# A ten-unit FFN head in four parts with its own weight layout, x scaled in place, and a third chunk of gates ahead of the first use of the normed channels

## What was changed

The head takes ten units, in four parts over K (chunks 0 to 3, 4 to 6, 7 to 10, 11 to 15), and the order of the transfers is new: the first parts of units come after 8 slots of `w_ada` where they came after 14. The head's weights have a tensor of their own, in which the two halves (gate and up) of a part lie side by side, so one DMA fills a slot where there were two. x is multiplied by the norm's factor in place in `hT`, four chunks ahead of the modulation; all 16 chunks of x are loaded again afterwards, where 10 were. The load of `cbc` and the reloads stand at the end of the head, `cbc` first; the making of `sbc` becomes the first tick, after the first unit past the head, and the later ticks are dealt out differently. In the mixer the gates of chunk 2 are computed ahead of the loop, after the last pool projection.

```diff
-NHEAD = 9
-KCUTS = ((0, 6), (6, 11), (11, 16))
+NHEAD = 10
+KCUTS = ((0, 4), (4, 7), (7, 11), (11, 16))
 HEAD_ORDER = (
-    "a0 a1 a2 a3 a4 a5 a6 a7 a8 a9 a10 a11 a12 a13 "
-    "u0.0 a14 u1.0 a15 u2.0 a16 u3.0 a17 u4.0 a18 a19 u5.0 a20 u6.0 "
-    "a21 u7.0 a22 u8.0 a23 u0.1 a24 u1.1 a25 u2.1 a26 u3.1 a27 a28 "
-    "u4.1 a29 u5.1 a30 u6.1 a31 u7.1 u8.1 u0.2 u1.2 u2.2 u3.2 u4.2 u5.2 "
-    "u6.2 u7.2 u8.2 "
+    "a0 a1 a2 a3 a4 a5 a6 a7 u0.0 u1.0 a8 u2.0 a9 u3.0 "
+    "a10 u4.0 a11 u5.0 u6.0 a12 a13 u0.1 u1.1 a14 u2.1 u3.1 a15 u7.0 "
+    "a16 u4.1 u5.1 a17 u6.1 u7.1 a18 a19 u8.0 u8.1 a20 a21 u0.2 u1.2 "
+    "a22 u2.2 a23 u9.0 a24 u9.1 u3.2 a25 u4.2 a26 u5.2 a27 u6.2 u7.2 "
+    "a28 u8.2 a29 u9.2 a30 a31 u0.3 u1.3 u2.3 u3.3 u4.3 u5.3 u6.3 u7.3 "
+    "u8.3 u9.3 "
...
+        Bsg2 = hview(4224, 2, TOWN, F32)
...
                 while q < q1:
-                    sh = fill_kc(wi[q])
-                    su = fill_kc(wi[NH + q])
-                    tick()
-                    tick()
-                    if q % 2 == 1 and q0 == 0 or q % 2 == 0 and q0 == 32:
+                    sh = fill_kc(wi(q, 0))
+                    su = fill_kc(wi(q, 1))
+                    if q > q_first:
                         tick()
+                        tick()
+                        if q0 == 0 or q % 2 == 0 and q0 == 32 or q % 4 == 0 and q0 == 16:
+                            tick()
                     ffn_evict(q - q0, pair_mm(sh, su, tbs, False), tbs)
+                    if q == q_first:
+                        tick()
                     q += 1
...
-            for d in range(2):
+            for d in range(3):
                 for k in range(2):
                     sl_p[(d, k)] = fill_kc(w_in[24 + 16 * k + d])
-            sl_pool = fill_kc(w_in[16 + 7])
+                if d == 1:
+                    sl_pool = fill_kc(w_in[16 + 7])
...
             pool_mm(7, sl_pool)
             pool_dve(7)
+            sigs.clear()
+            for k in range(2):
+                for hi in range(2):
+                    gate_p(2, k, hi)
+                    sigs.pop(0)()
             for d in range(KC):
                 g = d // 4
-                if d >= 2:
-                    sl_g = g2 if d == 2 else g_fill(d)
+                if d >= 3:
+                    sl_g = g_fill(d)
...
-            return fill_slot([(w1_in[u][:, k0:k1, :], n, P, 0), (w1_in[NH + u][:, k0:k1, :], n, P, n * P)])
+            return fill_slot([(w1_head[u][:, 2 * P * k0:2 * P * k1], 1, 2 * P * n, 0)])
...
+            def x_scale(kc):
+                op_tt(hT[:, kc, :], hT[:, kc, :], rs[:], ALU.mult, [Bh.r(kc), Brs.r(0)], [Bh.r(kc)])
+            def x_mod(kc):
+                op_act(nT[:, kc, :], hT[:, kc, :], AF.Identity,
+                       [Bh.r(kc), Bgs.r(0, kc, kc + 1), Bada.r(0, kc, kc + 1)], [Bn.r(kc)],
+                       bias=adaT[:, kc:kc + 1], scale=gsT[:, kc:kc + 1])
...
+            for kc in range(4):
+                x_scale(kc)
...
-                        rms_apply(0, i // 2, 0, T)
+                        if i // 2 + 4 < KC:
+                            x_scale(i // 2 + 4)
+                        x_mod(i // 2)
...
-                            if y == T and u >= 4:
-                                i = u - 4
-                                S.add("sp", lambda e: e.dma_start(
-                                    out=hT[:, 2 * i:2 * i + 2, :],
-                                    in_=xT[256 * i:256 * i + 256, :].rearrange("(k p) t -> p k t", p=P)),
-                                    writes=[Bh.rr(2 * i, 2 * i + 2)], dma=("xr", i))
...
             S.add("sp", lambda e: e.dma_start(out=cb, in_=cbc), writes=[Btn.rr(0, 2)], dma="cb")
-            op_act(sbc, cb, AF.Silu, [Btn.rr(0, 2)], [SBC_R])
+            for i in range(0, KC, 4):
+                x_reload(i, i + 4, i)
+            def make_sbc():
+                op_act(sbc, cb, AF.Silu, [Btn.rr(0, 2)], [SBC_R])
+            tickq.append(make_sbc)
```

More of the change, by code:

```diff
@@ L158, in build_nc @@
     cbc = nc.dram_tensor("cbc", [P, D], F32, kind="ExternalInput").ap()
-    w1_in = nc.dram_tensor("w1_in", [2 * NH, P, KC, P], F32, kind="ExternalInput").ap()
+    w1_head = nc.dram_tensor("w1_head", [NHEAD, P, 2 * D], F32, kind="ExternalInput").ap()
+    w1_in = nc.dram_tensor("w1_in", [2 * (NH - NHEAD), P, KC, P], F32, kind="ExternalInput").ap()
     w1_out = nc.dram_tensor("w1_out", [KC, P, NH, P], F32, kind="ExternalInput").ap()
@@ L488, in ffn @@
                     q = head()
+                    q_first = q
                 while q < q1:
-                    sh = fill_kc(wi[q])
-                    su = fill_kc(wi[NH + q])
-                    tick()
-                    tick()
-                    if q % 2 == 1 and q0 == 0 or q % 2 == 0 and q0 == 32:
+                    sh = fill_kc(wi(q, 0))
+                    su = fill_kc(wi(q, 1))
+                    if q > q_first:
                         tick()
+                        tick()
+                        if q0 == 0 or q % 2 == 0 and q0 == 32 or q % 4 == 0 and q0 == 16:
+                            tick()
                     ffn_evict(q - q0, pair_mm(sh, su, tbs, False), tbs)
+                    if q == q_first:
+                        tick()
                     q += 1
@@ L753, in sig_place @@
                 i = 2 * d + k
+                if d == 2:
+                    return Bsg2.ap3[:, k, 512 * hi:512 * hi + 512], Bsg2.r(k, 512 * hi, 512 * hi + 512)
                 if d < 2 and i < 3:
@@ L770, in g_fill @@
                 return [fill_kc(w_in[24 + d]), fill_kc(w_in[40 + d])]
-            abs_ = [ab_fill(0), ab_fill(1)]
-            g2 = g_fill(2)
-            abs_.append(ab_fill(2))
+            abs_ = [ab_fill(d) for d in range(3)]
             sigs = []
@@ L882, in head_fill @@
             n = k1 - k0
-            return fill_slot([(w1_in[u][:, k0:k1, :], n, P, 0), (w1_in[NH + u][:, k0:k1, :], n, P, n * P)])
+            return fill_slot([(w1_head[u][:, 2 * P * k0:2 * P * k1], 1, 2 * P * n, 0)])
         def ffn1_head():
             late = []
+            LASTP = len(KCUTS) - 1
             def run_late(keep):
@@ L890, in run_late, with x_reload @@
                     late.pop(0)()
+            def x_scale(kc):
[4 more added lines that the diff above has]
+                       bias=adaT[:, kc:kc + 1], scale=gsT[:, kc:kc + 1])
+            def x_reload(c0, c1, key):
+                S.add("sp", lambda e: e.dma_start(
+                    out=hT[:, c0:c1, :], in_=xT[c0 * P:c1 * P, :].rearrange("(k p) t -> p k t", p=P)),
+                    writes=[Bh.rr(c0, c1)], dma=("xr", key))
+            for kc in range(4):
+                x_scale(kc)
             for item in HEAD_ORDER:
@@ L916, in ffn1_head @@
                             op_act(pa, psum[bk][:, 0:w], AF.Copy, [psr(bk)], [pr])
-                        elif p == 1 or hu == 1:
+                        elif p < LASTP or hu == 1:
                             op_tt(pa, psum[bk][:, 0:w], pa, ALU.add, [psr(bk), pr], [pr])
@@ L922, in ffn1_head @@
                             op_act(tmp[:, ti, 0:w], tmp[:, ti, 0:w], AF.Silu, [Btmp.r(ti, 0, w)], [Btmp.r(ti, 0, w)])
-                    if p == 2:
+                    if p == LASTP:
                         def fin(u=u, x=x, y=y, w=w, ti=ti, pa=pa, pr=pr):
                             op_tt(Bp.ap3[:, u, x:y], tmp[:, ti, 0:w], pa, ALU.mult, [Btmp.r(ti, 0, w), pr], [Bp.r(u, x, y)])
-                            if y == T and u >= 4:
-                                i = u - 4
-                                S.add("sp", lambda e: e.dma_start(
-                                    out=hT[:, 2 * i:2 * i + 2, :],
-                                    in_=xT[256 * i:256 * i + 256, :].rearrange("(k p) t -> p k t", p=P)),
-                                    writes=[Bh.rr(2 * i, 2 * i + 2)], dma=("xr", i))
                         late.append(fin)
@@ L951, in ffn1_head, with w1_chunk, w2_chunk @@
             return NHEAD
-        ffn(0, w1_in, w1_out, TB3, ffn1_head, ffn1_last)
+        def w1_chunk(q, half):
+            return w1_in[half * (NH - NHEAD) + q - NHEAD]
+        def w2_chunk(q, half):
+            return w2_in[half * NH + q]
+        ffn(0, w1_chunk, w1_out, TB3, ffn1_head, ffn1_last)
         mixer()
@@ L1038, in ffn2_head @@
             return split_head(w2_in, NH, ffn_evict, TB2[0:1], TB2[1:2], 3, mixer_late_norm)
-        ffn(2, w2_in, w2_out, TB2, ffn2_head, ffn2_last)
+        ffn(2, w2_chunk, w2_out, TB2, ffn2_head, ffn2_last)
         n_out = S.dmacnt["o"]
@@ L1107, in _prep_inputs @@
     wb_t = np.ascontiguousarray(wb.reshape(4, 2, P, 4, P).transpose(0, 3, 2, 1, 4)).reshape(KC, P, 2, P)
+    w1t = tile_cols(inp["w1_in"])
+    w1h = np.empty((NHEAD, P, 2 * D), dtype=np.float32)
+    for u in range(NHEAD):
+        for (k0, k1) in KCUTS:
+            n = (k1 - k0) * P
+            w1h[u, :, 2 * P * k0:2 * P * k0 + n] = w1t[u][:, k0:k1].reshape(P, n)
```

(5 more changed lines are left out.)

## The computation

```python
ada = (silu(c) @ w_ada + b_ada).reshape(bsz, 3, 3, 2048)   # shift, scale, gate of three sub-layers
h = x
n = modulate(rms_norm(h, g_ffn1), ada[:, 0, 0], ada[:, 0, 1])
h = h + 0.5 * ada[:, 0, 2][:, None, :] * swiglu(n, w1_in, w1_out)      # 2048 -> 2 x 5632 -> 2048

n = modulate(rms_norm(h, g_mix), ada[:, 1, 0], ada[:, 1, 1])
proj = n @ w_in                                # glu_in | pool_in | gate_a | gate_b
gate_a, gate_b = sigmoid(...), sigmoid(...)    # 2048 columns each
y_a = conformer_conv_branch(glu_in, ...)       # GLU, depthwise conv of 31, layer norm, silu, @ w_a_out
y_b = pool_branch(pool_in, ...)                # trailing means of 2, 4, 8, 16, then a grouped matmul
h = h + ada[:, 1, 2][:, None, :] * ((gate_a * y_a + gate_b * y_b) @ w_out)

n = modulate(rms_norm(h, g_ffn2), ada[:, 2, 0], ada[:, 2, 1])
h = h + 0.5 * ada[:, 2, 2][:, None, :] * swiglu(n, w2_in, w2_out)
out = rms_norm(h, g_final)
```

## Baseline

| | us |
|---|---|
| Median of 3 timed runs | 2653.2 (2652.7 to 2653.56) |
| Profiled execution, its own time | 2652.66 |
| Its span on core 2, the slowest of the profile | 2651.1 |
| TensorE matmul busy (PE) | 2509.2, 95% of the span |
| VectorE (DVE), ScalarE (ACT), GpSimd (POOL) busy | 989.2, 427.5, 313.0 |
| Mean granted TensorE clock, die 0 and die 1 | 0.990, 0.984 |

### One profiled run, no edit

The page is one execution under the profiler, slowest core; times in us unless marked ns, Lnnn a source line. Parts: engine busy times, 40 slices in busy tenths (PEclk is TensorE's granted clock), DMA queues, the critical chain, the costliest instruction groups (busy, mean ns, idle before and its releaser), DMA issues.

```text
span 2651.1 us, 37822 instructions; the slowest of 8 cores (2642.1 to 2651.1 us)
## 1 busy us (share of the span) xinstructions
PE 2509.2 (95%) x14634; PEld 1411.0 (53%) x14754; DVE 989.2 (37%) x1416; ACT 427.5 (16%) x765; POOL 313.0 (12%) x588
## 2 busy tenths in 40 slices
PE   1699899999999999999899999999999999999997
PEld 1465566666666666577544444444444444444445
DVE  5155555444455445655832223521021110211126
ACT  3322100000000012522511111420000000000013
POOL 1130111111111110100111100000000000000002
PEclk9999999999999999999999999999999999999998
DMA  9999899788998996653284545344444444444435
GB/s 224 147 151 196 139 166 165 128 151 144 154 161 135 166 156 133 143 109 68 59 185 83 92 74 99 64 80 80 80 73 73 77 80 80 73 73 77 68 60 163
DMA packets 105870, 306.79 MB, mean 116 GB/s; under 512 B 12512, under 2 KB 32864, under 8 KB 105568
## 3 DMA queue, kind: packets, MB, share of 16 engines
q0 software_dynamic: 81328, 260.12, 60.3%
q1 hardware_dynamic: 24368, 44.26, 5.2%
HBM read 542.84 MB, written 16.78 MB: 211 GB/s over the span
## 4 chain that ended last, share of the span: by engine, by line
PE 87%; DMA 6%; DVE 2%; ACT 2%; issue 2%; SPq 1%; DVEq 0%; POOL 0%; ACTq 0%; POOLq 0%
PE ps L272 87%; DMA ring<-w_in 3%; ACT nT L282 1%; DMA hT<-xT 1%; DVE U L286 1%; DMA U<-cbc 1%; DVE rs L303 1%; SPq L595 1%; DVE hT L297 0%; DMA U<-hT 0%; ACT L282 0%; DVE hT L286 0%; ACT rs L282 0%; ACT hT L282 0%; DVE rs L286 0%
## 5 line engine op out<-in xcount | busy, mean ns | idle before, releaser
L272 PE MATMUL ps<-nT,ring 128*128 128x352 bf16 (+2 forms) x9266 | 1652.4, 339 | 43.1 <-DMA ring<-w_in 16.2
L272 PEld LDWEIGHTS ps<-nT,ring 128*128 128x128 bf16 x9344 | 915.1, 98 | 768.7 <-issue 51.2
L272 PE MATMUL ps<-U,ring 128*128 128x352 bf16 (+3 forms) x4441 | 798.8, 339 | 11.4 <-DMA U<-hT 9.4
L272 PEld LDWEIGHTS ps<-U,ring 128*128 128x128 bf16 x4480 | 436.9, 98 | 362.8 <-issue 13.6
L282 ACT ACTIVATE tmp<-ps 128x512 f32<-128x512 f32 (+1 forms) x275 | 146.0, 534 | 1728.4 <-PE ps L272 1709.5
L286 DVE TENSOR_TENSOR U<-tmp,ps 128x352 bf16<-128x352 f32 (+1 forms) x193 | 114.6, 596 | 785.5 <-PE ps L272 778.4
L297 DVE SCALAR_TENSOR_TENSOR hT<-ps,ghT,hT 128x352 f32<-128x352 f32 (+3 forms) x288 | 182.7, 635 | 362.3 <-PE ps L272 360.4
L319 POOL DMA_DIRECT2D ring<-w_in x268 | 142.2, 534 | 1169.5 <-PE ps L272 1142.0
L382 DVE SCALAR_TENSOR_TENSOR ring<-ring,rs 128x2048 bf16<-128x2048 bf16 x112 | 252.6, 2284 | 29.0 <-ACT rs L282 29.0
L319 POOL DMA_DIRECT2D ring<-w_out x118 | 62.4, 530 | 574.1 <-PE ps L272 560.6
L297 DVE SCALAR_TENSOR_TENSOR tmp<-ps,pp_sb,tmp 128x512 f32<-128x512 f32 x58 | 43.5, 751 | 187.4 <-ACT tmp L282 169.5
(11 more groups left out here) (62 smaller groups left out, 523.3 us busy)
## 6 DMA issues: line engine op xcount, KB each, us to landing
ring<-w_in POOLq DMA_DIRECT2D x214, 512.0 KB, 5.9
ring<-w_adaD POOLq DMA_DIRECT2D x112, 512.0 KB, 8.7
ring<-w_out POOLq DMA_DIRECT2D x80, 512.0 KB, 5.7
ring<-w_ada POOLq DMA_DIRECT2D x32, 512.0 KB, 22.8
ring<-w_out POOLq DMA_DIRECT2D x38, 384.0 KB, 6.2
hT<-xT SPq DMA_DIRECT2D x4, 2112.0 KB, 21.2
hscr<-hT SPq DMA_DIRECT2D x16, 512.0 KB, 8.0
hT<-hscr SPq DMA_DIRECT2D x16, 512.0 KB, 17.5
```

The costliest lines, as they stand in the source:

```text
L272: e.matmul(o, l, r, start=st, stop=sp, skip_group_check=sk),
```

## A guess before measuring

Transfers bound the first 240 us, then a wait for cbc leaves a hole. Head 14 us and hole up to 18, less 10 given back, net 20 to 22 in FFN 1; mixer adds 10: 2622 us, range 2608 to 2640.

## Measured

Faster: a run takes 1.7% less time than it did.

The changed kernel takes 2608.99 us (median, 2607.45 to 2610.31) against 2653.38 us before on the same chip: 44.4 us less, ratio 0.9832 with a 95% interval of 0.9815 to 0.9849. In some executions the cores of a die ran at a lower granted clock and took some per cent longer; these are left out of all numbers here.

The account below looks back on a forecast made before the run.

Parts of the forecast that it names:

- The head: 14 us by a tenth unit in the same 240 us: FFN 1's head: w_ada's last slot about 10 us later, 300 matmuls (45 us) behind it, one unit more: 14 us won.
- The early start: In the head: the change starts PE some 20 us earlier, where units had waited for 14 w_ada slots until about 82 us.
- The hole: up to 18 us back: Behind the head, 240 to 300 us: cbc loads early, 282 matmuls need 42 us, up to 18 us of hole and low clock go.
- 10 us given back to saturated transfers: Units 10 to 15: five slots per 14.3 us, about 180 GB/s against 165 moved, plus six x chunks: 10 us lost.
- The mixer: 10 us: Mixer: 64 gate matmuls (about 14 us) fill PE's 9.4 us wait for the normed channels, clock 0.74 behind it: 10 us won.
- The strongest way to the other side, starved units and 2665 us: Units 10 to 15: ring starves them on saturated DMA during x reloads, new holes and low clock for 45 us: 2665 us.

## Afterwards

### Why the prediction was right in direction and 13 us short

The main cause of the 44.4 us: two waits of TensorE went away, and they are more than half of the gain. On a median core the profiled kernels differ by 42.0 us: 13.3 us between the end of the head and FFN 1's first output, 10.5 us from there to the mixer's output projection, 17.5 us in the head (it ends 3.2 us sooner and holds one unit of 14.3 us more) and 0.7 us behind.

The first wait is the one behind the head. The 112 reductions on VectorE need silu of c, whose 1 MB load stood behind five reloads of x on the same queue; ScalarE stood 27.9 us for it, VectorE 29.0 us for ScalarE, and the evictions with it. Moving that load ahead of the reloads and changing nothing else made the old kernel 16.3 us faster (2640.4 against 2656.7 us on one chip). The second is the mixer's wait for the normed channels: taking the third chunk's gates back into the loop brought a wait of up to 12.7 us back, and cost 13.2 us on a median core between FFN 1's first output and the mixer's output projection.

The head's 17.5 us are shown in part. Without its tenth unit the changed kernel was 4.7 us slower; with the first parts of the units later its head ended 4.8 us later, and with two DMAs for each slot in place of one 2.9 us later. If these add up, they are 12.4 us; no run divides the rest (the four parts, the order behind them, the scaling of x in place). All the runs come from different kernels and chips, so that 16.3, 13.2 and 12.4 make 41.9 us is a check of size, not a proof.

Point by point:

- *The head: 14 us by a tenth unit in the same 240 us.* Too small, and right by luck as far as it went. The prediction took the 60.8 us of matmuls from 178.7 us on as the backlog behind the last slot of `w_ada`, and let that slot come 10 us later. In fact that stretch began with earlier parts of units, the last slot landed at 184.6 us (median), and in the changed kernel at 186.6: 2.0 us later, not 10. The two errors cancel: 178.7 + 10 is 188.7, and the last parts did start at 189.7 us. Its 45 us for the 300 matmuls behind that were good (43.4 us in the trace). But 178.7 + 10 + 45 is 234, and the prediction rounded it to "near 240 us again". Measured on a median core, the head ends at 234.1 us with ten units where it was 237.3 with nine: 14.3 + 3.2 = 17.5 us. What made room for the tenth unit is that the work behind the last slot fell from some 350 matmuls to 300, at nearly the same landing.
- *The early start.* The prediction said that PE starts some 20 us earlier. That is so: from 60 to 80 us TensorE is busy for 17.7 us where it was 3.4. It did not say that the transfers would gain by it. They did: from 60 to 180 us the cores moved 162 to 164 GB/s, where it was 150 to 156; some 2% of it is the new layout. With the late start restored the head lost 4.8 us, and through the transfers: from 80 to 120 us they fell from about 158 to 133 GB/s while PE worked off the matmuls that had piled up, and the last slot of `w_ada` landed 5.3 us later.
- *The hole: up to 18 us back.* Right, in size and in cause. From the end of the head to the first output eviction the old kernel took 121.0 us for seven units of 14.3 us (100.1): 20.9 us lost, of which about 3 us are the first output's own matmuls ahead of its eviction. The wait for cbc as its cause is shown by the run that moved that load alone, worth 16.3 us.
- *10 us given back to saturated transfers.* The term that was furthest off. The changed kernel takes 93.4 us for six units (85.8): 7.6 us, again with those 3 us in it, so 4 to 5 us given back. The prediction charged five slots to each unit; unit 10 takes only two, because the reductions start behind it, so the six units use 27. That is still more than came in time: from 235 to 307 us the weights' queue moved 8.87 MB on the slowest core, 17 slots, beside the reloads of x. The other ten must have been loaded ahead, and the ring has ten slots; this is worked out and not tested. PE ran full from 235 to 320 us, and the debt came due once, at the first slots of `w1_out`, with 3.2 us of waiting and a granted clock of 0.91. By the changed kernel's busy time:

```profile
300.00:320.00 20.00, 20.00 (x136) 13.11 (x134) 12.13 (x15) 1.85 (x4) 3.18 (x6) 1.00 1.03 166
320.00:340.00 20.00, 16.82 (x103) 10.38 (x101) 8.34 (x13) 0.00 (x0) 3.71 (x7) 0.91 1.04 170
340.00:360.00 20.00, 20.00 (x136) 13.12 (x135) 11.58 (x15) 0.00 (x0) 3.17 (x6) 1.00 1.03 171
```

  33 matmuls of 0.149 us are missing in the middle line, 4.9 us, and the lines around it are full.
- *The mixer: 10 us.* Right: 10.5 us on a median core of the first comparison, 13.2 us on the chip of the experiment.
- *The strongest way to the other side, starved units and 2665 us.* It did not come: in that execution no wait of 0.4 us or more of units 10 to 15 on the ring shows on any of the eight cores. On the chip with the slower transfers there are such waits, of at most 1.2 us each.

Of the 13 us, 5 to 6 lie in what was given back and 3.5 in the rounded end of the head. About 1 us more comes from the mixer and what follows it, 1 us from the prediction's own rounding, and some 2 us from the spread of the cores, which it did not look at: the time is that of the slowest core, and the eight ends lie within 4 us of each other in the profiled execution after, 9 us before.

What page and trace say together: the Trainium skill, "DMA: Bandwidth & Descriptors", section "Queues, rings and completion order", says that on each DMA engine a queue's descriptors are consumed in the order of its ring. The trace agrees: behind five reloads the 1 MB load landed last, at 267.9 us and 26.2 us after its issue, 3.2 us behind the fifth reload; issued ahead of them it landed after 12.0 us.

### What to carry to other kernels

A small load that an engine needs soon must not be issued behind a bulk load that nobody needs yet: look in the chain for a DMA whose wait is many times its size, and move that load alone before rebuilding a stage. While transfers are the limit, give the matmul engine small pieces early, so that it frees buffers early too: here the same pieces given later let the last transfer land 5.3 us later. When a row of the chain is read as "behind the last slot", look in the timeline at which transfer it was. When a stretch asks for more than the transfers give, count what is buffered ahead of it before charging the whole difference: a short stretch pays the debt only where the buffer ends.

### What was not expected of the hardware

- The same saturated head differs between chips, and between the cores of one: it ends at 233.4 to 236.4 us on the eight cores of one chip, at 233.3 to 236.5 on a second, and at 234.9 to 243.3 on a third, whose cores moved 157 to 160 GB/s from 80 to 120 us where those of the other two moved 160 to 163. The rest of the kernel, from the first output eviction of FFN 1 to the end, agreed within 1 us on a median core of all three (2277.2 to 2277.5 us).
- Moving the load of cbc to the very start is not free: it is issued at 8.1 us behind x, and the load of x that ends the first step lands at 36.5 us where it was 33.3 us before, on the slowest cores; the medians are 35.2 and 33.3 us, with a spread of 3 us. Whether this is the cause of those 2 us was not tested.
- Two DMAs for each slot of the head, with runs of half the length, kept GpSimd busy for 14 to 16 us of 40 where one DMA took 9 to 10, and moved about 2% fewer bytes per second (153 to 157 GB/s against 157 to 160 on the same chip, 60 to 180 us).
